# Scattering a pair of experts with 128-row products, and copying gate and up ahead of the rows

### Which function is being tuned?

```python
def moe_ffn(h, router_w, router_b, w_gate, b_gate, w_up, b_up, w_down, b_down):
    logits = (h @ router_w + router_b).astype(jnp.float32)
    top_v, top_i = lax.top_k(logits, TOP_K)
    top_w = jax.nn.softmax(top_v, axis=-1)
    combine = jnp.sum(jax.nn.one_hot(top_i, N_EXPERTS, dtype=jnp.float32) * top_w[..., None], axis=-2)
    out = jnp.zeros(h.shape, jnp.float32)
    for e in range(N_EXPERTS):
        g = jnp.minimum(h @ w_gate[e] + b_gate[e], SWIGLU_LIMIT)
        u = jnp.clip(h @ w_up[e] + b_up[e], -SWIGLU_LIMIT, SWIGLU_LIMIT)
        act = g * jax.nn.sigmoid(SWIGLU_ALPHA * g) * (u + 1.0)
        out = out + combine[..., e:e + 1] * (act @ w_down[e] + b_down[e]).astype(jnp.float32)
    return out.astype(h.dtype)
...
    x = layer_norm(DEEPNORM_ALPHA * x + (1.0 + g2) * ffn, ln2_g[l], ln2_b[l])
```

### What was edited?

The rows of both tasks of a pair are kept one under the other, task X on partitions 0 to 63 and task X+1 on 64 to 127, and one product of 128 rows scatters both. The even paired turns scatter nothing; the odd ones do four steps for the pair. The choice of both tasks is turned at once, and two small products read the token weights by slot, so that VectorE multiplies the rows by their weight ahead of the scatter and adds the products to out_acc without a scalar. The one in (1 + g2) is added once. ScalarE copies gate and up ahead of the high parts of the rows, and tok_b too in the single turns. Turns 1 to 29 are paired; the scatters of the rows of tasks 28 and later stay as they were.

```diff
--- before.py
+++ after.py
@@ -48,7 +48,8 @@
 OVER = SEQ // SLOTS - 1
 EXTRA = 16
 TASKS = E + EXTRA + 2
-FULL = E // 2 - 2
+FULL = E // 2 - 3
+SINGLE = E - 4
 GA = 10
 GG = 8
 F_COL = GA * COLS
@@ -211,9 +212,11 @@
         tok_a, tok_next = tok_ab[:, 0, :, :], tok_ab[:, 1, :, :]
         tok_b = place("tok_b", [P, KD, SLOTS], at=o_hT + 56 * KB)
         g2_cols = place("g2_cols", [P, 2, COLS], at=o_hT + 8 * KB)
-        y = place("y", [P, 2, COLS], at=o_hT + 12 * KB)
-        y_hi = place("y_hi", [P, 2, COLS], F32R, at=o_hT)
-        y_lo = place("y_lo", [P, 2, COLS], F32R, at=o_hT + 4 * KB)
+        pair_y = place("pair_y", [P, 2, 2, COLS], at=56 * KB)
+        pair_hi = place("pair_hi", [P, 2, 2, COLS], F32R, at=o_hT)
+        pair_lo = place("pair_lo", [P, 2, 2, COLS], F32R, at=48 * KB)
+        y, y_hi, y_lo = [t[:, 0, :, :] for t in (pair_y, pair_hi, pair_lo)]
+        weight = place("weight", [P, 2], at=o_hT + 137 * KB + 256)
         gu_sb = place("gu_sb", [P, FE], at=o_hT + 120 * KB)
         guT = place("guT", [P, FC, 2, SLOTS], at=o_hT + 122 * KB)
         act = place("act", [P, FC, SLOTS], at=o_hT + 132 * KB)
@@ -1085,11 +1088,11 @@
                                          stop=(u == GUP - 1 and kk == KPU - 1))
                 last.then_inc(gu_used, 1)
 
-            def turn_gate_up(X):
+            def turn_gate_up(X, chosen=0):
 
                 pe.wait_ge(gu_copied, X + 1)
                 if not (isinstance(X, int) and X == 0):
-                    pe.wait_ge(selT_copied, X)
+                    pe.wait_ge(selT_copied, X + chosen)
                 for c in range(FC):
                     last = T(bank[:, 4, c * P:(c + 1) * P], gu_sb[:, c * P:(c + 1) * P])
                 last.then_inc(guT_done, 1)
@@ -1101,6 +1104,31 @@
                 for tb in range(TB):
                     last = T(bank[:, 4, tb * P:(tb + 1) * P], sel2[:, tb, :])
                 last.then_inc(selT_done, 1)
+
+            def turn_pair_choice(X):
+
+                pe.wait_ge(sel2_ready, X + 2)
+                pe.wait_ge(biased, X + 1)
+                for tb in range(TB):
+                    T(bank[:, 4, tb * P:(tb + 1) * P], sel2[:, tb, :])
+                for tb in range(TB):
+                    last = pe.matmul(bank[:, 4, SEQ:SEQ + 2], sel2[:, tb, :], comb[:, tb, bass.ds(X, 2)],
+                                     start=(tb == 0), stop=(tb == TB - 1))
+                last.then_inc(selT_done, 2)
+
+            def scatter_pair(X, step):
+
+                tb, i = step // 2, step % 2
+                if step == 0:
+                    pe.wait_ge(y_lo_ready, X * 2 + 2)
+                    pe.wait_ge(selT_copied, X + 1)
+                if not (isinstance(X, int) and X == 1 and step == 0):
+                    pe.wait_ge(scatter_added, X * 8 + (4 * step - 8))
+                for part in (pair_hi, pair_lo):
+                    for half in range(2):
+                        last = pe.matmul(bank[:, 5 + half, :], selT[:, tb * P:(tb + 1) * P], part[:, half, i, :],
+                                         start=(part is pair_hi), stop=(part is pair_lo))
+                last.then_inc(scattered, 2)
 
             def scatter(X, step, banks=(5, 6)):
@@ -1141,18 +1169,25 @@
                 for u in range(GUP):
                     gate_and_up(X, odd, u)
                     if u == 0:
-                        turn_gate_up(X - 1)
+                        turn_gate_up(X - 1, 1 if paired and not odd else 0)
                     if biases:
                         bias(2 * u)
                         bias(2 * u + 1)
-                    if scatters:
+                    if scatters and not paired:
                         scatter(X - 2, u)
+                    if scatters and paired and odd and u:
+                        scatter_pair(X - 2, u - 1)
                     if odd and u >= 2:
                         gather(g, [2 * u - 3])
                     if u == GUP - 1:
-                        turn_choice(X - 1)
+                        if chooses or not paired:
+                            turn_choice(X - 1)
+                        elif odd:
+                            turn_pair_choice(X - 1)
                     for c in DOWN_AFTER[u]:
                         down(X - 1, c)
+                        if scatters and paired and odd and c == 2:
+                            scatter_pair(X - 2, 3)
                         if odd and c < 2:
                             gather(g, [2 * c])
 
@@ -1181,12 +1216,14 @@
             pe.wait_ge(combT_copied, 1)
...
+            turn(1, 1, False, 1, biases=True, paired=True)
             pe.wait_ge(bias_copied, GU)
             singles = pe.value_load(turns_i[0:1, 0:1], min_val=1, max_val=EXTRA + 1)
             with pe.Fori(0, FULL) as q:
-                turn(q * 2 + 2, 0, True, q + 2)
-                turn(q * 2 + 3, 1, True, q + 2)
+                turn(q * 2 + 2, 0, True, q + 2, paired=True)
+                turn(q * 2 + 3, 1, True, q + 2, paired=True)
+            turn(SINGLE, 0, True, PAIRS - 1, paired=True)
+            turn(SINGLE + 1, 1, True, PAIRS - 1, paired=True, chooses=True)
             turn(E - 2, 0, True, PAIRS)
             with pe.Fori(0, singles) as i:
                 turn(i + (E - 1), 1, True, i + PAIRS, gather_one)
@@ -1509,16 +1546,46 @@
                     act_.wait_ge(y_ready, X * 2 + (i + 1))
                     copy(y_hi[:, i, :], y[:, i, :]).then_inc(y_hi_ready, 1)
 
-            def turn(X, odd, g=None):
-
-                gate_up_out(X - 1, 1 - odd)
+            def pair_choice_out(X):
+
+                act_.wait_ge(selT_done, X + 2)
+                if not (isinstance(X, int) and X == 0):
+                    act_.wait_ge(scattered, X * 4)
+                    act_.wait_ge(y_ready, X * 2)
+                copy(selT[:, :], bank[:, 4, 0:SEQ])
+                for task in range(2):
+                    rows = slice(task * SLOTS, (task + 1) * SLOTS)
+                    for half in range(2):
+                        last = copy(weight[half * SLOTS:(half + 1) * SLOTS, task:task + 1], bank[rows, 4, SEQ + task:SEQ + task + 1])
+                last.then_inc(selT_copied, 2)
+
+            def pair_rows_hi(X, task):
+
+                if task == 0 and not (isinstance(X, int) and X == 0):
+                    act_.wait_ge(scattered, X * 4)
+                rows = slice(task * SLOTS, (task + 1) * SLOTS)
+                for half in range(2):
+                    act_.wait_ge(y_ready, X * 2 + (half + 1))
+                    copy(pair_hi[rows, half, :, :], pair_y[rows, half, :, :]).then_inc(y_hi_ready, 1)
+
+            def turn(X, odd, g=None, paired=False, chooses=False):
+
                 if not odd:
                     tokens_b(g)
                 sigmoid(X - 1)
                 if odd:
                     tokens_out(g)
-                choice_out(X - 1)
-                rows_hi(X - 1)
+                if chooses or not paired:
+                    if chooses:
+                        act_.wait_ge(scattered, (X - 1) * 4)
+                    choice_out(X - 1)
+                    gate_up_out(X, odd)
+                    rows_hi(X - 1)
+                else:
+                    if odd:
+                        pair_choice_out(X - 1)
+                    gate_up_out(X, odd)
+                    pair_rows_hi(X - 1, 1 - odd)
 
             tokens_out(0, (6, 7))
             act_.wait_ge(combT_done, 1)
@@ -1526,21 +1593,23 @@
             tokens_b(0)
             act_.activation(warm[:, :], ones[:, 0:1], ACT.Sigmoid)
             act_.wait_ge(tables_done, 1)
-            turn(1, 1, 1)
+            gate_up_out(0, 0)
+            turn(1, 1, 1, paired=True)
             singles = act_.value_load(turns_i[0:1, 0:1], min_val=1, max_val=EXTRA + 1)
             with act_.Fori(0, FULL) as q:
-                turn(q * 2 + 2, 0, q + 1)
-                turn(q * 2 + 3, 1, q + 2)
+                turn(q * 2 + 2, 0, q + 1, paired=True)
+                turn(q * 2 + 3, 1, q + 2, paired=True)
+            turn(SINGLE, 0, PAIRS - 2, paired=True)
+            turn(SINGLE + 1, 1, PAIRS - 1, paired=True, chooses=True)
             turn(E - 2, 0, PAIRS - 1)
-            gate_up_out(E - 2, 0)
             with act_.Fori(0, singles) as i:
                 X = i + (E - 1)
                 sigmoid(X - 1)
                 tokens_one(i + PAIRS)
                 choice_out(X - 1)
                 gate_up_out(X, 1)
+                tokens_b(i + PAIRS)
                 rows_hi(X - 1)
-                tokens_b(i + PAIRS)
             last = singles + (E - 2)
             sigmoid(last)
             choice_out(last)
@@ -2055,6 +2124,41 @@
                     ins = dve.tensor_scalar(sel2[:, tb, :], slot_id2[:, :], pos1[:, tb, bass.ds(X, 1)], None, ALU.is_equal)
                 ins.then_inc(sel2_ready, 1)
 
+            def choose_pair(X):
+
+                if not (isinstance(X, int) and X == 0):
+                    dve.wait_ge(selT_done, X)
+                for j in range(2):
```

(68 more changed lines are left out.)

### What did one profiled run look like?

How to read it: one execution, slowest core, us unless ns; L and a number is a source line. 1 busy time by engine, 2 the same in 40 slices (tenths; PEclk the granted TensorE clock), 3 DMA queues, 4 the chain that set the end, 5 groups by cost and what they waited for, 6 DMA issues and landing times.

```text
span 1751.1 us, 22820 instructions
## 1 busy us (share of the span) xinstructions
PE 1656.5 (95%) x8275; PEld 959.8 (55%) x8275; DVE 959.3 (55%) x1317; ACT 503.2 (29%) x862; POOL 75.1 (4%) x141
## 2 busy tenths in 40 slices
PE   2899999999999999999999999999999999999994
PEld 1767887888877887633444344434443344344342
DVE  6896788875777888444343434343334333433227
ACT  2333344543553433311221112112211221122121
POOL 3110000100001100000000000000000000000000
PEclk8898999999999999999999999999999999999997
DMA  9996899997758897979999999999999999999963
GB/s 385 401 404 207 313 375 346 332 331 243 273 183 309 313 363 266 349 288 398 426 428 427 426 427 427 427 427 427 427 428 426 427 427 427 427 427 427 426 260 142
DMA packets 136244, 638.86 MB, mean 365 GB/s; under 512 B 12178, under 2 KB 13650, under 8 KB 76514
## 3 DMA queue, kind: packets, MB, share of 16 engines
q1 hardware_dynamic: 119360, 545.88, 77.5%
q0 software_dynamic: 15088, 89.46, 13.6%
q10 hardware_dynamic: 1746, 2.82, 0.4%
HBM read 635.99 MB, written 2.14 MB: 364 GB/s over the span
## 4 chain that ended last, share of the span: by engine, by line
PE 81%; DMA 10%; DVE 6%; issue 2%; ACT 1%; ACTq 0%; SPq 0%; DVEq 0%
PE bank L1083 24%; PE bank L1130 12%; PE bank L734 9%; PE bank L735 9%; PE bank L736 9%; PE bank L1060 7%; DMA late<-in_w_up 5%; PE bank L1117 4%; DMA raw<-in_w_in 2%; PE bank L677 2%; DVE acc L1569 2%; DVE raw_lo L1612 1%; DMA ada<-in_w_ada 1%; PE bank L1072 1%; DMA raw<-in_w_proj_a 1%
## 5 line engine op out<-in xcount | busy, mean ns | idle before, releaser
L2065 DVE SCALAR_TENSOR_TENSOR out_acc<-bank,comb,out_acc 128x512 f32<-128x512 f32 x264 | 185.8, 745 | 426.4 <-PE bank L1117 426.4
L735 PE MATMUL bank<-raw_lo,hT_hi 128*128 128x512 f32 x704 | 279.2, 397 | 0.0
L1130 PE MATMUL bank<-late,act 128*64 128x512 f32 x1056 | 249.9, 604 | 0.8 <-DVE act L2082 0.8
L1468 ACT ACTIVATE tok_ab<-bank,shift_col,gain_col 128x128 f32<-128x128 f32 (+1 forms) x288 | 106.5, 450 | 347.9 <-PE bank L1060 309.3
L1083 PE MATMUL bank<-raw,tok_b 128*64 128x512 f32 x816 | 186.3, 598 | 0.2
L1083 PE MATMUL bank<-raw,tok_ab 128*64 128x512 f32 x768 | 173.9, 594 | 0.0
L1612 DVE TENSOR_TENSOR raw_lo<-raw,w_hi_a 128x1024 fp32r<-128x1024 f32 x104 | 125.5, 1221 | 82.5 <-ACT w_hi_a L1211 82.3
L1211 ACT ACTIVATE w_hi_a<-raw 128x1024 fp32r<-128x1024 f32 x104 | 109.6, 1060 | 200.8 <-PE bank L736 131.1
L1211 ACT ACTIVATE w_hi_b<-raw 128x1024 fp32r<-128x1024 f32 x104 | 109.4, 1061 | 159.0 <-PE bank L736 123.2
L735 PEld LDWEIGHTS bank<-raw_lo,hT_hi 128*128 128x128 f32 x704 | 133.5, 190 | 29.6
L734 PE MATMUL bank<-w_hi_a,hT_hi 128*128 128x512 f32 x352 | 141.8, 403 | 6.8 <-issue 4.4
(11 more groups left out here) (310 smaller groups left out, 1869.1 us busy)
## 6 DMA issues: line engine op xcount, KB each, us to landing
late<-in_w_down SPq DMA_DIRECT2D x132, 1024.0 KB, 19.4
raw<-in_w_gate SPq DMA_DIRECT2D x99, 1024.0 KB, 17.5
raw<-in_w_up SPq DMA_DIRECT2D x99, 1024.0 KB, 19.6
raw<-in_w_in SPq DMA_DIRECT2D x72, 1024.0 KB, 7.1
raw<-in_w_ada POOLq DMA_DIRECT2D x40, 1024.0 KB, 7.0
late<-in_w_gate SPq DMA_DIRECT2D x33, 1024.0 KB, 17.4
late<-in_w_up SPq DMA_DIRECT2D x33, 1024.0 KB, 19.4
ada_b<-in_w_ada POOLq DMA_DIRECT2D x18, 1024.0 KB, 6.3
```

The source lines that it names most:

```text
L735: pe.matmul(o, a_hi, lo, start=False, stop=False)
L1130: last = pe.matmul(bank[half * SLOTS:(half + 1) * SLOTS, 2 + n // 2, :], act[:, c, :], ring[GU + c][:, n, :], start=(c == 0), stop=(c == F ...
L1468: last = act_.activation(dst(k), src[:, :, c, :], ACT.Identity, scale=gain_col[:, k:k + 1], bias=shift_col[:, k:k + 1])
L2065: dve.scalar_tensor_tensor(out=o, in0=bank[:, banks[half], :], scalar=comb[:, tb, bass.ds(X, 1)], in1=o, op0=ALU.mult, op1=ALU.add).then_i ...
```

### How long did it take before?

| | before |
|---|---|
| median of 3 runs | 1751.3 us |
| profiled execution, its own time | 1752.88 us |
| span of the trace | 1751.1 us |
| mean granted TensorE clock | 0.979 |
| TensorE matmul busy | 1656.5 us (95%) |
| VectorE busy | 959.3 us (55%) |
| ScalarE busy | 503.2 us (29%) |
| HBM read | 635.99 MB |
| L1083, products of gate and up | 186.3 + 173.9 us busy, 1584 products |
| L1130, products of down | 249.9 us busy, 1056 products |
| L2065, scattered rows added on VectorE | 185.8 us busy, 745 ns each |

### What was predicted before the run?

The prediction took the weight stream to bound the expert stage, 58.9 us a pair against TensorE's 57.70. From 1751.3 us it took 5.0 for tok_b's order and added 0.8 at the start: 1747.1, predicted as 1747 us, range 1743.5 to 1751.

### Faster or slower?

Change in run time: -0.2%.

The changed kernel takes 1746.8 us (median of 10 runs, 1745.94 to 1748.42) against 1750.95 us for the kernel before on the same occasions; the ratio is 0.998 with a 95% interval of 0.9971 to 0.9989, so 1.9 to 5.1 us less. The two profiled executions lie somewhat further apart than the medians, 1746.68 against 1752.88 us, with spans of 1744.9 and 1751.1 us.

A forecast was written before the change was run, and what follows sets the result against it.

The forecast's parts named there:

- the wait for tok_b: ScalarE ahead of turn 32: tok_b copied ahead of the rows removes 3.3 us of wait and 1.75 us of slower block.
- the sum: Whole kernel: 1751.3 us before, less 5.0 for tok_b's order, plus 0.8 for VectorE's added work, gives 1747.1 us.
- the stream hides what pairing saves: Paired turns: about 2 us less TensorE work a pair, about 28 us over fourteen, hidden by the stream's 58.9 us.
- the feared slow side: Paired turns: longer VectorE and ScalarE row steps cost 1 us a pair beyond the stream, about 1761 us; slower 0.10.
- what lies on the path is the order on ScalarE ahead of turn 32: End of the expert stage: only ScalarE's order before turn 32 was named as on the path, 5.0 us less.
- nearly none of it reaches the end: Fourteen pairs: of about 28 us less TensorE work almost nothing shortens the kernel; TensorE only meets the stream sooner.
- a paired step: Scatter in a pair: four full-height products can't overlap in twos, about 0.9 us a step against 0.66 us.
- VectorE's added work at the start of the expert stage: Ahead of the biased sums: adding one to g2_cols and two more choice columns adds 0.8 us, an estimate.

### Why the time was right and the account of it wrong in three steps

**The cause.** The kernel became 4.15 us faster (1750.95 to 1746.8, with an interval of 1.9 to 5.1) because ScalarE now copies gate and up, and the next task's tokens, ahead of the high parts of the rows (ScalarE's other copy, of a task's output) in front of turns 31 and 32. There TensorE stood still 2.75 us for the copy of gate and up and 3.28 us for that of the tokens, and each wait was followed by a block (16 products of gate and up) that took 5.35 us at a low clock, not 3.60. That order alone, with the old scatter, took the kernel from 1751.81 to 1743.94 us. The paired scatter brings nothing: the full change with the old order in the last turns took 1755.28 us, 3.5 us more than the kernel before.

**Right: the wait for tok_b.** (Turn X does gate and up of task X; task 32 is the last.) The prediction said that the copy of tok_b (the tokens of the next task) behind the rows, ahead of turn 32, cost 3.28 us of idle TensorE plus 1.75 us in a block at a lower clock, and that both would go. In the trace after, TensorE doesn't wait there and the block takes 3.60 us in place of 5.35 us: 5.0 us, as in the sum.

**Right: the stream hides what pairing saves.** The prediction said that TensorE is caught by the stream only near the end, and that 58.9 us of weights per pair would cover what TensorE saves. Between 860 and 1640 us TensorE waited for weights 4 times and 3.6 us before the change, 20 times and 23.2 us after it. DMA stays at 427 GB/s in both kernels, and the loads that held TensorE landed 58.95 us apart before (1515.07 and 1574.02 us) and 58.94 us apart after (1521.42 and 1580.36 us). With a twelfth of the weight bytes left unread a pair took 57.70 us in the kernel before and 56.31 us in the changed one, and the two kernels drew 26.3 us apart, 19.1 us of it between turns 2 and 30. So the feared slow side (longer row steps of VectorE and ScalarE that hold TensorE beyond the stream's pace, 1761 us) did not come. The Trainium skill, "DMA: Bandwidth & Descriptors", section "Where 436 GB/s comes from", puts the fabric's ceiling at 435 GB/s and lets about 358 GB/s bind for reads from HBM, a stack's 716 GB/s divided by its two cores. Here one core runs, and its traces hold 427 GB/s in every stretch from 850 to 1600 us; an estimate by 358 GB/s would give a pair 70 us, which no pair took, so here the measurement decides.

**Wrong: "what lies on the path is the order on ScalarE ahead of turn 32".** The same order also stood ahead of turn 31. There TensorE waited 2.75 us for the copy of gate and up, behind the rows' high parts, and ran its next block at a granted clock of 0.68. The prediction had nothing but the stream holding TensorE there. With the order alone changed, the stream did hold turn 31, but for 0.95 us and without a low-clock block. The missed term is 2.75 us of wait and 1.75 us in the block behind it, 4.5 us: in the full change turn 31 began without a wait, and its first block took 3.60 us, not 5.35 us.

**Wrong: "nearly none of it reaches the end", with no term for the last paired turns.** What TensorE saves is hidden by the stream, but the change doesn't only remove work, it moves scatters from the even turn into the odd one. In the changed kernel the stream last catches TensorE in turn 29, an odd one; behind that point TensorE alone sets the time, and turn 29 became 2.29 us longer (33.06 to 35.35): from its second block on it holds four scatter steps of 1.12 us where it held three of 0.66 us, 2.5 us, less 0.2 us in the rest. With the old order of ScalarE in the last turns all of that was paid: from the start of turn 29 the kernel took 179.10 us, against 176.94 before. With the new order about 1 us was (169.39 us, against 168.43 with the order alone), since the longer turn 29 covers the 0.95 us for which the stream would have held turn 31.

**Mis-sized: a paired step, and the start.** The step was put at 0.9 us and took 1.12 us, 0.28 us for each of its four full-height products, where two half-height products together took 0.33 us. So merging two tasks saved 5.3 - 4.5 = 0.8 us of a pair's scatters, not 1.7. The Trainium skill, "TensorE: Matmul & The Clock Gate", "Part 3: Packing small matmuls — row/col tiling", says that products that fill only part of the array can be put on different tiles of it and run at the same time; by that the half-height products were already packed, and the trace agrees: four took 0.66 us. VectorE's added work at the start of the expert stage was put at 0.8 us. TensorE's wait for it grew by 0.99 us, and turn 1 by 2.14 us (44.51 to 46.65), partly since the products after the longer wait ran slower: 3.68 us instead of 3.23 for the same eight down products. Of that 1.55 us were left at the start of turn 29; a second trace of the same program up to there had 0.93 us left, so this term is known to about 0.6 us.

The missed gain of 4.5 us was mostly offset by the missed costs, 2.3 us in turn 29 and 0.75 us (1.55 - 0.8) from the start, and that, not the sum, put the forecast on the measured time: it was luck. The two traces themselves lie 6.20 us apart and the medians 4.15, so the account by traces explains the medians only to about 2 us.

### What carries over to other kernels?

Behind a saturated weight stream, find the point at which the stream last holds the bound engine. Work taken away before it came back here as waiting for weights; work added after it was paid in time: the 2.29 us of turn 29 cost 2.16 us, or 0.96 us where they covered a wait of 0.95 us for weights. On an engine that works in program order, put what the bound engine waits for first (here a copy of 0.6 us and one of 1.0 us ahead of the rows); look for every place of the same pattern, since each cost about 5 us. Two products of half the rows that run side by side were nearly as good as one of full height (0.33 against 0.28 us), so merging them paid little.

### What I had not expected of the hardware

Waits of 2.75 and 3.28 us were followed by blocks at a mean granted clock of 0.68 (between the levels of 1.2 and 2.4 GHz), each 1.75 us longer. At the start of the expert stage, behind waits of 3.42 and 4.41 us, the granted clock from 765 to 770 us was 0.59 and 0.50. But waits of 0.95, 1.41 and 1.63 us for weights, in the middle of dense products, were not followed by longer blocks (3.65 us each). So a wait of up to 1.63 us cost no more than itself here, and one of about 3 us cost half as much again.
